# Two attentions of a transformer pair: the place of the value products in TensorE's order is moved

### Which function is being tuned?

```python
def window_attention_latent(q, k, v, kc, vc, sink_g):      # first block: 8 heads of 64
    def block(i):                                          # 128 queries
        keys = jnp.concatenate([kc, kb], axis=1)           # 256 context keys, band of 3 x 128
        ...
        return gqa_sink_attend(qb, keys, vals, bias, sink_g)

def gqa_sink_attend(qb, keys, vals, bias, sink_g):
    s = jnp.einsum('bqkgd,bskd->bkgqs', qb, keys) * (DH_A ** -0.5) + bias
    p = jax.nn.softmax(jnp.concatenate([s, s_sink], axis=-1), axis=-1)[..., :-1]
    o = jnp.einsum('bkgqs,bskd->bqkgd', p, vals)

def chunk_band_attention(q, k, v, rel_table):              # second block: 8 heads of 64
    def one_chunk(c):                                      # 64 queries, 9 chunks of 64 keys
        s = jnp.einsum('bqhd,bkhd->bhqk', qc, kc) * scale + bias
        p = jax.nn.softmax(s, axis=-1)
        return jnp.einsum('bhqk,bkhd->bqhd', p, vc)
```

### Which lines change?

The products of pair s - 1 go from between pieces 1 and 2 of pair s into the scores of pair s + 2, after two thirds of its key groups. The three pieces of pair s are turned in one run. The order of uses of the two shared banks follows: product, piece 0, piece 1, piece 2. VectorE copies the product out at the head of its round, before the row maxima.

```diff
     for s in range(n + 1):
+        if s:
+            use_of_product[s - 1] = len(freed)
+            freed.append((taken, s))
         for i in range(3):
-            if i == 2 and s:
-                use_of_product[s - 1] = len(freed)
-                freed.append((taken, s))
...
-            def turn(s, part):
-                for g in of_pair[s][part]:
+            def turn(s):
+                for g in of_pair[s]:
...
+            def weighted(v):
+                out = product(v)
+                for e, done in ((0, out_act), (1, out_dve)):
+                    mine = [pieces[g][4] for g in of_pair[v] if pieces[g][3] == e]
+                    if mine:
+                        pe.wait_ge(done, mine[-1])
+                if use_of_product[v] >= 2:
+                    pe.wait_ge(*freed[use_of_product[v] - 2])
+                tiles = pairs[v].tiles
+                for j in range(tiles):
+                    for e in range(2):
+                        last = nc.tensor.matmul(out[64 * e:64 * e + 64, :], pairs[v].values[e][j],
+                                         probT[:, v % 2, P * (e * tiles + j):P * (e * tiles + j) + P],
+                                         start=j == 0, stop=j == tiles - 1, skip_group_check=True)
+                last.then_inc(mixed, 1)
...
-                    for e, a, key in pair.keys:
+                    for i, (e, a, key) in enumerate(pair.keys):
+                        if i == 2 * len(pair.keys) // 3 and s >= 1:
+                            weighted(s - 1)
...
+                elif s >= 1:
+                    weighted(s - 1)
                 if 0 <= s < n:
-                    turn(s, slice(0, 2))
-                if s >= 1:
...
-                if 0 <= s < n:
-                    turn(s, slice(2, 3))
+                    turn(s)
...
             for s in range(-2, n + 1):
+                if s >= 1:
+                    v = s - 1
+                    dve.wait_ge(mixed, v + 1)
+                    nc.vector.tensor_copy(pairs[v].out, product(v)).then_inc(taken, 1)
                 u = s + 2
...
-                if s >= 1:
-                    v = s - 1
-                    dve.wait_ge(mixed, v + 1)
-                    nc.vector.tensor_copy(pairs[v].out, product(v)).then_inc(taken, 1)
                 if 0 <= s < n:
                     piece_out(dve, s, 1, nc.vector.tensor_copy, out_dve)
```

### What does the profiler show before the change?

How to read it: one execution, slowest core, us unless ns; L and a number is a source line. 1 busy time by engine, 2 the same in 40 slices (tenths; PEclk the granted TensorE clock), 3 DMA queues, 4 the chain that set the end, 5 groups by cost and what they waited for, 6 DMA issues and landing times. The chain is left out here.

```text
span 3249.8 us, 37123 instructions
## 1 busy us (share of the span) xinstructions
PE 3073.3 (95%) x14650; PEld 1746.2 (54%) x14650; DVE 1488.4 (46%) x2479; ACT 814.7 (25%) x1656; POOL 784.9 (24%) x635
## 2 busy tenths in 40 slices
PE   7999999999949999799999998899998999999999
PEld 4447756665424444344456656544445666665444
DVE  2216537664361111434322365412757877776234
ACT  3126524443121111312212116311111222222001
POOL 0004400000000110013113115321606655561323
PEclk9999999999979999899999999999999999999999
DMA  7210000002366888511000130011221221116543
GB/s 293 78 52 29 2 10 18 1 1 112 136 254 236 329 333 295 160 65 39 26 27 28 53 131 6 20 52 48 101 78 46 78 78 72 62 62 250 188 132 136
DMA packets 72316, 334.58 MB, mean 103 GB/s; under 512 B 10960, under 2 KB 12496, under 8 KB 58320
## 3 DMA queue, kind: packets, MB, share of 16 engines
q1 hardware_dynamic: 67536, 315.42, 25.5%
q0 software_dynamic: 4608, 16.78, 2.1%
HBM read 283.92 MB, written 48.23 MB: 102 GB/s over the span
## 5 line engine op out<-in xcount | busy, mean ns | idle before, releaser
L3222 PE MATMUL banks<-down_ring,down_sums 128*128 128x512 f32 x440 | 189.4, 593 | 2.8 <-DVE down_ring L3249 2.8
L822 PE MATMUL banks<-kT_b,qT_b 96*128 96x512 f32 (+1 forms) x384 | 158.7, 523 | 3.5 <-ACT prob_b L884 2.4
L2924 PE MATMUL banks<-hT,ffn_raw 128*128 128x512 f32 x352 | 156.5, 598 | 2.4 <-PEq L2426 1.3
L330 PE MATMUL banks<-w_in,hT 128*128 128x512 f32 (+1 forms) x384 | 157.5, 567 | 1.2 <-PEq L157 1.2
L728 POOL TENSOR_TENSOR prob<-prob,softmax_columns 128x640 f32<-128x640 f32 (+1 forms) x64 | 75.4, 1199 | 314.7 <-DVE softmax_columns L686 314.7
L3040 DVE SCALAR_TENSOR_TENSOR ffn_acc<-ffn_u,s_ffn_taps,ffn_acc 128x1023 f32<-128x1023 f32 x88 | 135.1, 1546 | 30.4 <-ACT ffn_acc L2977 28.8
L1281 POOL DMA_INDIRECT expert_x<-xn_rows,idxT x16 | 15.7, 983 | 529.7 <-POOLq L1018 522.6
L3222 PEld LDWEIGHTS banks<-down_ring,down_sums 128*128 128x128 f32 x440 | 83.7, 190 | 108.2 <-issue 102.7
L1662 PE MATMUL banks<-hT,side_ring 128*128 128x512 f32 x256 | 127.6, 618 | 1.3 <-PEq L2214 1.3
L1317 PE MATMUL banks<-expert_wg,expert_xT 128*128 128x512 f32 x256 | 114.8, 602 | 2.4 <-ACT expert_xT L1354 1.7
L330 PEld LDWEIGHTS banks<-w_in,hT 128*128 128x128 f32 x384 | 72.0, 190 | 81.7 <-issue 78.3
(11 more groups left out here) (580 smaller groups left out, 6119.2 us busy)
## 6 DMA issues: line engine op xcount, KB each, us to landing
down_ring<-in_w_down SPq DMA_DIRECT2D x132, 256.0 KB, 2.8
expert_wg<-in_w_gate SPq DMA_DIRECT2D x16, 2048.0 KB, 15.2
expert_wu<-in_w_up SPq DMA_DIRECT2D x16, 2048.0 KB, 20.7
expert_wd<-in_w_down SPq DMA_DIRECT2D x16, 2048.0 KB, 8.5
ffn_raw<-in_w_ffn SPq DMA_DIRECT2D x22, 1024.0 KB, 6.1
wmod_slab<-in_w_mod SPq DMA_DIRECT2D x6, 2048.0 KB, 8.0
act_rows<-ffn_acc SPq DMA_DIRECT2D x22, 512.0 KB, 2.7
act_rows<-act_rows SPq DMA_DIRECT2D x22, 512.0 KB, 8.6
```

Of the source, the lines that this page charges most:

```text
L330: last = nc.tensor.matmul(c.ps[:, base + a:base + b], h[:, q, :], k.w_in[i][:, q, 0:b - a], start=q == 0, stop=q == KD - 1)
L822: last = nc.tensor.matmul(scores(u)[:, a:b], heads[u // 2].q[u % 2], heads[u // 2].keys[u % 2][:, a:b], start=True, stop=True, skip_group_ ...
L2924: last = nc.tensor.matmul(c.bank(fi), wt[:, q, :], x[:, q, :], start=q == 0 and m != 2, stop=q == 3, skip_group_check=True)
L3222: return nc.tensor.matmul(c.bank(4 * (p % 2) + t), stationary_of(s)[:, P * t:P * t + P], w[s % RING][:, 0, :], start=j == 0, stop=j == N - 1)
```

### How fast was the old version?

| what | us |
|---|---|
| median of three runs (3252.05 to 3257.2) | 3254.76 |
| the profiled execution, its span | 3251.59, 3249.8 |
| TensorE busy | 3073.3 (95%) |
| value products (L660), windowed stage, first to last start | 263.8 to 394.0 |
| value products (L660), banded stage, first to last start | 1951.5 to 2062.8 |
| weight loads of L660 idle until ScalarE's copy, window and band | 11.8 and 9.2 |
| weight loads of L620 idle until GpSimd's multiplication, window and band | 6.1 and 12.1 |

### What happened to the run time?

Change in run time: +0.36%.

The changed kernel takes 3265.72 us (median; 3263.76 to 3270.5) against 3254.76: ratio 1.0036, 95% interval 1.0024 to 1.0047. It is slower by about 11 us where 3257 was forecast, outside the forecast range. The profiled execution took 3265.52 us.

What follows compares the result with a forecast made beforehand. TensorE was taken to set the pace in both attentions, the steady windowed period staying about 4.5 us. Terms of +4, -2.5 (partly given back) and +1 us were summed to +2 us: 3257 us, range 3249 to 3265.

Steps and rivals of the forecast that it cites:

- the price of the broken scores: TensorE, steady windowed pair: two thirds of the scores' 1.17 us precede the products, and the period stays about 4.5 us.
- the stop is moved, not removed: TensorE: the 0.51 us stop before the products returns before piece 2, which starts 1.41 us after the first turn.
- the wait for VectorE's copy of piece 2: Windowed products wait 0.2 to 0.3 us for that copy in about 16 of 32 pairs: +4 us.
- the gain of the pairs without a third piece: The window's 8 such pairs lose their stop, some 0.3 us each: -2.5 us, partly given back to GpSimd.
- the band +1 us: Banded attention: five-tile pairs stay level or lose a little, small pairs gain; about +1 us together.

### Why was the prediction wrong?

**The main cause.** The change made the kernel 11 us slower (ratio 1.0036, 1.0024 to 1.0047) because it puts the value products inside a run of scores on TensorE. The two heads of a pair stream side by side on the two halves of the rows, so a run of scores lasts as long as its longer head, and the products, which use all rows, start only when both heads are through. Unbroken, the scores of a pair with five tiles of keys took 1.28 us; in two parts, of 512 and of 256 columns of the longer head, they take 1.06 + 0.62 us. With the break alone put into the old kernel, holding only two small transposes, the period of a steady windowed pair went from 4.52 to 4.92 us and the windowed stage grew by 7.4 us of the 10.2 us that the whole change costs there (in the banded stage by 4.4 of 7.0). With the scores left unbroken in the window and all else as changed, the period was 4.49 us and that stage took 128.8 us, against 130.3 before and 140.5 as changed.

**The step that failed: the price of the broken scores, which was put at nothing.** The forecast counted "two thirds of the scores' 1.17 us" on the way to the products, as if weight-load time could be cut anywhere and each part cost its share, and concluded that the period stays about 4.5 us. It became 4.91. The forecast's own terms don't give 4.5: a break adds one more issue gap of 0.17 us, which it counted on the way to the products and not in the period, so they add up to 4.69. The other 0.2 us is that the parts do not last their share: with the gap behind each, 0.95 us (0.78 + 0.17) and 0.50 us (0.39 + 0.11) were counted, and 1.06 and 0.62 were measured. The parts follow the longer head: 256 columns beside 128 took 0.62 us, 256 beside 256 took 0.64. In a windowed interval where nothing else held the products, moving the cut so that the heads are even brought 4.90 us down to 4.69, and without the break the interval took 4.49: half of the break's price is the uneven cut, half is the second end. The Trainium skill, "TensorEngine Tiling (Array Packing)", Key Properties, says that changing the tiling mode drains TensorE; the trace fits that, with 0.33 us between the last weight load of the second part and the next load of full-row work. No run here separates such a drain from the streaming of the last keys.

**Right: the stop is moved, not removed.** The turned probabilities go through two shared PSUM banks in pieces: pieces 0 and 1, of four tiles, are emptied by ScalarE, and piece 2, of two tiles, by VectorE. The forecast said that the stop of 0.51 us before the products, the bank of piece 0 that ScalarE must empty, would come back before piece 2. It did: 0.55 us, again 1.41 us after the first turn. So in the steady pairs the change had nothing to win there with which to pay for the break.

**Right in mechanism, wrong in place and size: the wait for VectorE's copy of piece 2.** The products now need that copy, and the forecast priced the wait at 0.2 to 0.3 us in some 16 windowed pairs, 4 us in all. In the steady pairs it did not show: the copy ended 2.75 us after the first turn and not 3.0 (it followed the reciprocal without the hand-over of 0.1 us that was added, which no run shows), and the broken scores themselves brought the products to 2.84 us. It showed where the next scores are short: 0.42 us of a 0.75 us stop. With piece 2 emptied by ScalarE the windowed stage lost 2.7 us and the steady period stayed at 4.90 us. The 7.4 us of the break and these 2.7 us come near the stage's 10.2 us; they were measured in different kernels, so that is no proof that nothing else costs time.

**Wrong as changed: the gain of the pairs without a third piece.** Pairs of four tiles have no piece 2, so nothing takes over their stop; they were to win 2.5 us in the window. The two intervals of each eight in which only such products stand went from 4.15 and 3.94 us to 3.92 and 4.15 us: nothing. With the scores left unbroken in the window they took 3.52 and 4.15 us, so there was a gain, about 0.4 us in each eight pairs, and the break took it.

**Open.** The forecast gave the band +1 us; it lost 7.0, of which the break alone explains 4.4. From the second eight pairs on it explains most: eight pairs took 28.6 us before, 29.9 with the break alone and 30.2 as changed. With ScalarE emptying piece 2 the banded stage took 112.9 us in place of 113.3, so the wait for the copy is 0.4 us of the rest. The remainder lies mostly in the first, short pairs (first to eighth row maximum: 20.6 us before, 20.9 with the break alone, 22.8 as changed). The first 8 to 9 us of the stage ran at a granted clock of 0.50 in every kernel; there the interval up to the fourth row maximum went from 3.07 us to 3.99, and with the break alone it stayed at 3.08. Why was not taken apart.

### What carries over to other kernels?

In this kernel a run of small matmuls that share the array by rows lasted as long as its longer half and a fixed end, and nothing of full width started before. Price an insertion by what it adds to both, one more end and the columns by which the halves of each part differ, and not by shares of the weight-load time; measure a part from its first weight load to the first load of the work behind it. Before work is moved away from a wait, look up which buffer the wait is for: if the next work in line needs the same buffer, the wait comes along. If something must stand between such matmuls, put it at the end of the run, or where both halves have streamed equally much.

### What did the runs show of the hardware?

The length of a run of scores, from its first weight load to the next work's, follows the columns of the longer head closely (float32, granted clock 1.00): 0.41 us for 128 columns (scores of one key tile cut in two, with the break alone in the old kernel), 0.62 for 256, 0.85 for 384, 1.06 for 512 and 1.28 for 640 in the unbroken run. That is 0.21 to 0.23 us for each 128 columns and 0.2 us for the run itself. This 0.2 us is what even a well-placed break adds: the windowed intervals with four-tile scores, whose halves are even, went from 4.18 to 4.39 us with the break alone. The exception is the even first part in the band, 0.95 us for 384 columns, where a key group that waits for another had been moved forward.
